# Thirty weight loads of 1 MB in pairs, as 2 MB transfers with rows of 16384 bytes, in an eight-core decoder block

## The chip, the cores and the metric

One Trainium2 chip, all 8 NeuronCores. Each core computes its own 64 of the 512 positions and reads every weight itself; the cores exchange nothing. The time is the device time of the slowest core, in microseconds; a kernel's time is the median of its runs.

## The reference, cut

Everything is float32. One block of a decoder: attention over the 128 best keys of an indexer beside a gated linear recurrence, merged, and then an MLP.

```python
mod = silu(c) @ w_ada + b_ada                       # shift1, scale1, gate1, shift2, scale2, gate2
h = rms_norm(x, norm1_g) * (1 + scale1) + shift1
proj = h @ w_in                                     # queries, keys, values, gates
out_a = dsa_attention(...)
out_b = hgrn2_chunkwise(...)
merged = sigmoid(gate_a) * (out_a @ w_proj_a) + sigmoid(gate_b) * (out_b @ w_proj_b)
x = x + gate1 * (merged @ w_out)
h2 = rms_norm(x, norm2_g) * (1 + scale2) + shift2
y = square(relu(h2 @ w_mlp1 + b_mlp1)) @ w_mlp2 + b_mlp2      # 1024 -> 4096 -> 1024
x = x + gate2 * y
```

## The kernel before, in words

**Units.** All weights, about 90 MB, come to each core as 87 units. A unit is a tile of 128 partitions x 2048 floats: 8192 bytes in each partition, 1 MB in all, and it lies in memory as 128 rows one behind the other. The host puts the units into the order of their loading, `ORDER` (lines 55 to 73). There are four kinds. "ada" units are used by VectorE (line 481). "p1" and "p2" units are split into a high and a low part by ScalarE and VectorE and used by TensorE from the copies. "pe" units, numbered 0 to 52, are used by TensorE straight from the buffer (line 721, the helper through which nearly all matmuls go). pe 1 to 20 are the remaining projections; pe 21 to 52 (`E_MLP` = 21) are the MLP.

**Buffers.** There are 18 buffers of 8 KB a partition: 8 in a ring, and 10 more (`ADDED`, line 75) that come free while the kernel runs, in places where other tiles lay before. `ring_plan` (line 81) gives each unit of `ORDER` its buffer, the count of that buffer's loads so far, and the unit that was in it before: always the buffer that was filled longest ago. One buffer (`ONCE`) is filled a single time.

**Loading.** SyncE issues all unit loads in the order of `ORDER`, one DMA a unit, onto one queue (lines 266 to 280). Ahead of a load it waits until the unit before it in that buffer is used up (`used_up`, line 235): for a pe unit n, until TensorE's count `pe_used` is n. The wait holds up every load behind it. When a load has landed, the buffer's semaphore `loaded` rises by 16. The last unit, pe 52, comes as two halves of 512 KB, each with a semaphore of its own (lines 274 to 279), and after it SyncE waits only for the output.

**Use in the MLP.** `MLP` (line 104) names the order: up 0, up 1, down 0, up 2, down 1, up 3, down 2, down 3, with four units each. `unit_products` (line 732) waits for one unit's landing and issues eight matmuls of 512 columns, with 64 positions as the stationary side. Behind the first unit of a step come, where they are due, four transposes of an "up" result (line 1018); VectorE adds the bias and squares them. Down 3 ends with pe 52's halves. VectorE then turns the sums into the output with six operations (lines 710 to 716), and two DMAs write it.

Of the kernel before, what the change touches and what calls it, by code (L numbers as in the profile page):

```python
# [22 lines left out]
P = 128  # L23
# [24 lines left out]
UNIT = 2048  # L48
RING = 8
# [5 lines left out]
ORDER = []  # L55
# [8 lines left out]
E_MLP = E_OUT + N_OUT  # L64
N_PE = E_MLP + N_UP + N_DOWN
# [5 lines left out]
for _n in range(1, N_PE):  # L71
    ORDER += [("pe", _n)] + ([("ada", ADA_BEHIND[_n])] if _n in ADA_BEHIND else [])
AT = {u: n for n, u in enumerate(ORDER)}

ADDED = {("ada", 11): "x", ("pe", 0): "x", ("pe", 11): "splits", ("ada", 21): "splits", ("pe", 12): "splits", ("pe", 13): "splits",
         ("ada", 23): "kd", ("pe", 16): "f", ("pe", 18): "kd_nat", ("pe", 3): "decay"}
# [4 lines left out]
def ring_plan():  # L81

    slot, load, before, loads, oldest = [], [], [], [0] * (RING + len(ADDED)), 0
    for s, u in enumerate(ORDER):
        if s < RING:
            slot.append(s)
            before.append(None)
        elif u in ADDED:
            slot.append(RING + list(ADDED).index(u))
            before.append(None)  # L90
        else:
            if ORDER[oldest] == ONCE:
                oldest += 1
            slot.append(slot[oldest])
            before.append(ORDER[oldest])
            oldest += 1
        loads[slot[s]] += 1
        load.append(loads[slot[s]])
    return slot, load, before


SLOT, LOAD, BEFORE = ring_plan()

MLP = [("up", 0), ("up", 1), ("down", 0), ("up", 2), ("down", 1), ("up", 3), ("down", 2), ("down", 3)]


def hybrid_block(nc, xt, c, cols, consts, units, out):
    with ExitStack() as ctx:
# [3 lines left out]
        def place(name, offset, shape, dt=F32):  # L112
            return nc.alloc_sbuf_tensor_at(name, shape, dt, offset=base + offset)

        LATE = 64 * KB
        places = [8 * KB * i for i in range(RING)] + [128 * KB, 136 * KB] + [LATE + 8 * KB * i for i in range(4)] + [176 * KB, 152 * KB, 184 * KB, 184 * KB]
        ring = [place(f"ring{i}", at_, [P, UNIT]) for i, at_ in enumerate(places[:RING + len(ADDED)])]
        w_hi = place("w_hi", LATE, [P, SPLITS, UNIT // 2], F32R)
        w_lo = place("w_lo", LATE + 16 * KB, [P, SPLITS, UNIT // 2], F32R)
        h_hi = place("h_hi", LATE + 32 * KB, [P, KC, T], F32R)  # L120
# [35 lines left out]
        at = [M0]  # L156
# [34 lines left out]
        def sem(name):  # L191
            return ctx.enter_context(nc.semaphore(name))

        loaded = [sem(f"loaded{i}") for i in range(RING + len(ADDED))]
# [35 lines left out]
        def landed(kind, n):  # L230

            s = AT[kind, n]
            return SLOT[s], (loaded[SLOT[s]], 16 * LOAD[s])

        def used_up(kind, n):

            if kind == "ada":
                return ada_used, 2 * n + 2
            if kind == "p1":
                return p1_done, 2 * n + 2  # L240
            if kind == "p2":
                return wlo_ready, KC + 2 * n + 2
            return (pe_used, n) if n else (uq_done, 1)
# [16 lines left out]
        @block.sync  # L260
        def _(sp):
            sp.dma_start(c_row[:], c).then_inc(c_loaded, 16)
            sp.dma_start(col[:], cols).then_inc(col_loaded, 16)
            for j in range(4):
                sp.dma_start(xT[:, 2 * j:2 * j + 2].rearrange("p k t -> p (k t)"), xt[j]).then_inc(x_loaded[j], 16)
            for s, (kind, n) in enumerate(ORDER):
                if (kind, n) == ("ada", 7):
                    sp.dma_start(con[:], consts).then_inc(con_loaded, 16)
                if BEFORE[s]:
                    sp.wait_ge(*used_up(*BEFORE[s]))  # L270
                elif (kind, n) in ADDED:
                    sp.wait_ge(*region_free[ADDED[kind, n]])
                width = 2 * W1 if kind == "p1" else 1536 if (kind, n) == ("pe", 0) else UNIT
                if (kind, n) == ("pe", N_PE - 1):

                    for i in range(2):
                        w = slice(i * UNIT // 2, (i + 1) * UNIT // 2)
                        sp.dma_start(ring[SLOT[s]][:, w], units[s][:, w]).then_inc(last_loaded[i], 16)
                    break
                sp.dma_start(ring[SLOT[s]][:, 0:width], units[s][:, 0:width]).then_inc(loaded[SLOT[s]], 16)  # L280
            sp.wait_ge(y_ready, 1)
            sp.dma_start(out[:, 0:T // 2], y[:, 0:T // 2]).then_inc(written, 16)
            sp.wait_ge(written, 32)
# [14 lines left out]
        def _(act):  # L298
# [15 lines left out]
            def split_p2(j):  # L314
                n = KC + j
                s, there = landed("p2", j // 2)
                act.wait_ge(*there)

                if j < SPLITS:
                    act.wait_ge(p1_done, n - SPLITS + 1)  # L320
                elif j % 4 == 3:
                    act.wait_ge(f_done if j == 7 else v_done, 4)
                else:
                    act.wait_ge(p2_done, j - SPLITS + 1 - (j - SPLITS) // 4)
                a(w_hi[:, n % SPLITS], ring[s][:, 1024 * (j % 2):1024 * (j % 2) + 1024], ACT.Copy).then_inc(whi_ready, 1)  # L325

            for k in range(KC):
                s, there = landed("p1", k // 2)
                act.wait_ge(*there)
                if k >= SPLITS:  # L330
                    act.wait_ge(p1_done, k - SPLITS + 1)
                w0 = W1 * (k % 2)
                a(w_hi[:, k % SPLITS, 0:S1], ring[s][:, w0:w0 + S1], ACT.Copy).then_inc(whi_ready, 1)
                act.wait_ge(scaled_ready, k + 1)
                a(h_hi[:, k], xT[:, k], ACT.Identity, bias=SHIFT1[:, k:k + 1]).then_inc(hhi_ready, 1)  # L335
                a(h_own[:, k], xT[:, k, O0:T], ACT.Identity, bias=SHIFT1[:, k:k + 1]).then_inc(hown_ready, 1)
# [127 lines left out]
        def _(dve):  # L464
# [9 lines left out]
            def ada(n):  # L474

                s, there = landed("ada", n)
                dve.wait_ge(*there)
                for i in range(2):
                    f = n + KC * i if n < KC else 2 * n + i
                    w = ring[s][:, i * D:(i + 1) * D]  # L480
                    v.tensor_tensor_reduce(out=w, in0=w, in1=c_act[:], scale=1.0, scalar=col[:, V_BADA + f:V_BADA + f + 1],  # L481
                                           op0=ALU.mult, op1=ALU.add, accum_out=mod[:, f:f + 1]).then_inc(ada_used, 1)
# [655 lines left out]
```

## Time and profile before

| | us |
|---|---|
| three runs | 292.65, 294.29, 290.75 (median 292.65) |
| the profiled execution | 292.08 |
| its span, slowest core (core 7) | 290.3 |
| spans of the other seven cores | 286.0 to 289.5 |
| TensorE busy, of the span | 249.3 (86%) |
| VectorE busy | 170.2 (59%) |
| ScalarE busy | 77.4 (27%) |
| DMA queue q1, share of 16 engines | 95.4% |
| moved | 93.30 MB, mean 321 GB/s |

A span runs from a core's first instruction to its last. All times within a trace count from the span's start. TensorE's clock is granted in parts of 2.4 GHz; 0.50 is 1.2 GHz. A packet is what one DMA engine moves at a time; a load of 1 MB is 128 packets of 8192 bytes, 8 on each of the 16 engines, and 16 small ones that tell of the landing.

### The profile page before, as it was taken

What the parts mean: (1) busy time and instruction counts of PE and PEld (TensorE: products, weight loads), DVE (VectorE), ACT (ScalarE), POOL (GpSimd) and SP (SyncE); (2) the same over time, 40 slices, a digit from 0 to 9 for tenths busy, and PEclk for the clock granted to TensorE, in tenths of its full rate; (3) what the DMA queues carried; (4) which work ended last, traced back from release to release, by engine and by line L of the source; (5) the groups of instructions that cost most, each with busy time, mean ns of one, the idle gap of its engine ahead of it and who ended that gap; (6) DMA issues with size and microseconds to landing.
All of it is one profiled execution on the core that took longest, in us unless ns stands there. A gap on an engine that the chain in (4) does not pass through costs nothing.

```text
span 290.3 us, 3579 instructions; the slowest of 8 cores (286.0 to 290.3 us)
## 1 busy us (share of the span) xinstructions
PE 249.3 (86%) x1446; PEld 152.8 (53%) x1446; DVE 170.2 (59%) x319; ACT 77.4 (27%) x136; POOL 1.7 (1%) x10
## 2 busy tenths in 40 slices
PE   5229878799999999999988999999659999997754
PEld 1217656578888877888546853634233333323112
DVE  2978999965972799999999996500130130101004
ACT  5432242457215741400330007620210000002000
POOL 1000000000000000000000000000000000000000
PEclk9999999999977999999999999999958999999998
DMA  5999999999999999989799999999999999999992
GB/s 146 310 308 344 347 338 333 334 343 303 346 332 351 345 335 308 327 287 323 280 292 321 331 351 350 339 348 347 343 345 354 349 294 335 338 349 334 347 358 92
DMA packets 13842, 93.30 MB, mean 321 GB/s; under 512 B 1537, under 2 KB 2049, under 8 KB 3458
## 3 DMA queue, kind: packets, MB, share of 16 engines
q1 hardware_dynamic: 13682, 92.95, 95.4%
q8 instruction: 11, 0.18, 0.2%
q10 hardware_dynamic: 144, 0.13, 0.1%
q14 instruction: 5, 0.04, 0.1%
HBM read 92.81 MB, written 0.26 MB: 321 GB/s over the span
## 4 chain that ended last, share of the span: by engine, by line
PE 38%; DVE 36%; DMA 17%; issue 4%; ACT 3%; SPq 1%; DVEq 0%
PE bank L721 36%; DMA ring<-in_units 17%; DVE ring L481 13%; DVE score L605 4%; DVE top L604 4%; DVE w_lo L520 2%; DVE xT L535 2%; DVE h_lo L541 2%; ACT h_hi L335 2%; DVE decay L584 1%; DVE attn L628 1%; DVE kd L586 1%; DVE hg_qk L635 1%; DVE hg_ef L637 1%; PE bank L977 1%
## 5 line engine op out<-in xcount | busy, mean ns | idle before, releaser
L481 DVE CUSTOM_DVE_ANT_0 ring<-ring,c_act,col 128x1024 f32<-128x1024 f32 x48 | 59.6, 1280 | 1.4 <-DMA ring<-in_units 1.2
L721 PE MATMUL bank<-h_hi,w_hi 128*128 128x512 f32 x72 | 30.8, 428 | 10.7 <-DVE h_lo L541 10.7
L721 PE MATMUL bank<-ring,uT 128*64 128x512 f32 (+1 forms) x136 | 29.8, 574 | 6.9 <-DMA ring<-in_units 6.9
L721 PE MATMUL bank<-ring,h 128*64 128x512 f32 x128 | 30.7, 632 | 3.9 <-DVE h L688 3.2
L721 PE MATMUL bank<-h_lo,w_hi 128*128 128x512 f32 x72 | 29.5, 409 | 0.0
L721 PE MATMUL bank<-h_hi,w_lo 128*128 128x512 f32 x72 | 29.5, 409 | 0.0
L695 DVE TENSOR_TENSOR u_in<-bank,col 128x512 f32<-128x512 f32 x4 | 2.8, 691 | 45.4 <-PE bank L1018 45.4
L520 DVE TENSOR_TENSOR w_lo<-ring,w_hi 128x1024 fp32r<-128x1024 f32 (+1 forms) x20 | 21.1, 1058 | 9.6 <-ACT w_hi L325 8.6
L721 PE MATMUL bank<-ring,h_own 128*64 128x512 f32 (+2 forms) x160 | 26.4, 454 | 0.0
L721 PE MATMUL bank<-w_hi,h_hi 128*128 128x512 f32 x64 | 25.8, 404 | 0.0
L721 PE MATMUL bank<-w_hi,h_lo 128*128 128x512 f32 x64 | 25.0, 390 | 0.0
L721 PE MATMUL bank<-w_lo,h_hi 128*128 128x512 f32 x64 | 24.9, 389 | 0.0
L721 PEld LDWEIGHTS bank<-ring,uT 128*64 128x64 f32 x136 | 9.1, 136 | 25.0 <-issue 14.6
L721 PEld LDWEIGHTS bank<-h_hi,w_hi 128*128 128x128 f32 x72 | 14.6, 203 | 14.1 <-DVE w_lo L520 10.5
L721 PEld LDWEIGHTS bank<-ring,h 128*64 128x64 f32 x128 | 9.5, 146 | 23.4 <-issue 17.8
L721 PEld LDWEIGHTS bank<-ring,h_own 128*64 128x64 f32 x160 | 10.5, 136 | 13.3 <-issue 12.3
L721 PEld LDWEIGHTS bank<-h_hi,w_lo 128*128 128x128 f32 x72 | 14.4, 200 | 3.3
L721 PEld LDWEIGHTS bank<-h_lo,w_hi 128*128 128x128 f32 x72 | 14.6, 202 | 2.7
L455 ACT ACTIVATE u_sb<-bank 128x512 f32<-128x512 f32 x4 | 2.4, 598 | 47.9 <-PE bank L721 47.9
L325 ACT ACTIVATE w_hi<-ring 128x1024 fp32r<-128x1024 f32 x12 | 12.6, 1059 | 4.0 <-PE bank L721 4.0
L721 PEld LDWEIGHTS bank<-w_lo,h_hi 128*128 128x128 f32 x64 | 12.0, 188 | 2.9 <-issue 0.5
L721 PEld LDWEIGHTS bank<-w_hi,h_hi 128*128 128x128 f32 x64 | 12.0, 188 | 2.9 <-issue 0.5
(208 smaller groups left out, 306.0 us busy)
## 6 DMA issues: line engine op xcount, KB each, us to landing
ring<-in_units SPq DMA_DIRECT2D x81, 1024.0 KB, 19.9
ring<-in_units SPq DMA_DIRECT2D x4, 900.0 KB, 18.3
xT<-in_xt SPq DMA_DIRECT2D x4, 512.0 KB, 8.0
ring<-in_units SPq DMA_DIRECT2D x2, 512.0 KB, 30.5
ring<-in_units SPq DMA_DIRECT2D x1, 768.0 KB, 12.8
out<-y SPq DMA_DIRECT2D x1, 128.0 KB, 1.7
out<-y ACTq DMA_DIRECT2D x1, 128.0 KB, 1.8
col<-in_cols SPq DMA_DIRECT2D x1, 124.5 KB, 2.7
```

Source lines behind the costliest of these rows:

```text
L325: a(w_hi[:, n % SPLITS], ring[s][:, 1024 * (j % 2):1024 * (j % 2) + 1024], ACT.Copy).then_inc(whi_ready, 1)
L335: a(h_hi[:, k], xT[:, k], ACT.Identity, bias=SHIFT1[:, k:k + 1]).then_inc(hhi_ready, 1)
L481: v.tensor_tensor_reduce(out=w, in0=w, in1=c_act[:], scale=1.0, scalar=col[:, V_BADA + f:V_BADA + f + 1], op0=ALU.mult, op1=ALU.add, accum ...
L520: v.tensor_tensor(w_lo[:, n % SPLITS, 0:width], src, w_hi[:, n % SPLITS, 0:width].bitcast(F32), ALU.subtract).then_inc(wlo_ready, 1)
L535: v.scalar_tensor_tensor(out=xT[:, k], in0=xT[:, k], scalar=A1[:, k:k + 1], in1=bank[0][:], op0=ALU.mult, op1=ALU.mult).then_inc(scaled_re ...
L541: v.scalar_tensor_tensor(out=h_lo[:, k], in0=xT[:, k], scalar=SHIFT1[:, k:k + 1], in1=h_hi[:, k].bitcast(F32), op0=ALU.add, op1=ALU.subtra ...
L584: step(v.tensor_tensor_scan(rev(decay, n - 1), rev(fT, n), ones[:, 0:1].to_broadcast([P, n]), 1.0, ALU.mult, ALU.min))
L586: step(v.tensor_tensor(kd[:, b, 0:O0], kd[:, b, 0:O0], decay[:, b, 0:O0], ALU.mult))
L604: step(v.max(top8[:], score[:]))
L605: step(v.match_replace(score[:], top8[:], score[:], TAKEN))
L628: v.copy_predicated(attn[OWN:P], lvl[OWN:P, (l + 1):(l + 2)].to_broadcast([OWN, BH, OWN]), heads_of(bank[1 + (l + 1) % 2][OWN:P, 0:BH * OW ...
L721: return nc.tensor.matmul(out_, lhsT, rhs, start=start, stop=stop, skip_group_check=True)
```

## The change

The loads of pe 21 to pe 50 go in 15 pairs. The two units of a pair lie side by side in memory as one block of 2 MB in which each partition's row of the second unit follows its row of the first (the host does this), and two buffers that are neighbours in a partition take them as one tile of 16384 bytes a partition. Eight such neighbours are named in `NEIGHBOURS`; one buffer of the ring is in none. Up to pe 20 the plan is as before. A pair takes the neighbours whose later load is the oldest, waits until both units before it are used up, and tells of its landing with one semaphore, that of the first buffer, for both units. pe 51 and pe 52 are loaded singly as before, pe 51 into the buffer that is in no pair, pe 52 in its two halves.

```diff
+        if ORDER[s + 1] == ("pe", E_MLP):
+            break
+
+    signal, at = list(slot), {t: n for n, t in enumerate(slot)}
+    for s in range(len(slot), len(ORDER) - 2, 2):
+        a, b = min(NEIGHBOURS, key=lambda ab: max(at[ab[0]], at[ab[1]]))
+        loads[a] += 1
+        before += [(ORDER[at[a]], ORDER[at[b]]), None]
+        slot += [a, b]
+        signal += [a, a]
+        load += [loads[a]] * 2
+        at[a], at[b] = s, s + 1
+    for s in range(len(ORDER) - 2, len(ORDER)):
+        a = min((t for t in at if t != RING + len(ADDED) - 1), key=lambda t: at[t])
+        loads[a] += 1
+        before.append((ORDER[at[a]],))
+        slot.append(a)
+        signal.append(a)
+        load.append(loads[a])
+        at[a] = s
+    return slot, load, before, signal
+
+
+NEIGHBOURS = ((0, 1), (2, 3), (4, 5), (6, 7), (8, 9), (10, 11), (12, 13), (14, 16))
...
+        for a, b in NEIGHBOURS:
+            wide[a] = place(f"wide{a}", places[a], [P, 2 * UNIT])
+            ring[a], ring[b] = wide[a][:, 0:UNIT], wide[a][:, UNIT:2 * UNIT]
...
-            return SLOT[s], (loaded[SLOT[s]], 16 * LOAD[s])
+            return SLOT[s], (loaded[SIGNAL[s]], 16 * LOAD[s])
...
                 if BEFORE[s]:
-                    sp.wait_ge(*used_up(*BEFORE[s]))
+                    for load in BEFORE[s]:
+                        sp.wait_ge(*used_up(*load))
...
+                if kind == "pe" and E_MLP <= n < N_PE - 2:
+                    if (n - E_MLP) % 2 == 0:
+                        pair = units[s:s + 2].rearrange("a p w -> (a p w)").rearrange("(p w) -> p w", p=P)
+                        sp.dma_start(wide[SLOT[s]][:], pair).then_inc(loaded[SIGNAL[s]], 16)
+                    continue
...
+    for s in range(AT["pe", E_MLP], AT["pe", N_PE - 2], 2):
+        units[s:s + 2] = units[s:s + 2].transpose(1, 0, 2).reshape(2, P, UNIT).copy()
```

The pairs and what they wait for, worked out from the plan: pe 21, 22 for pe 9 and ada 20; 23, 24 for pe 11 and ada 21; 25, 26 for pe 12 and 13; 27, 28 for pe 10 and ada 22; 29, 30 for pe 14 and 15; 31, 32 for ada 23 and pe 18; 33, 34 for pe 17 and 19; 35, 36 for pe 20 and 8; 37, 38 for pe 21 and 22; and so on in twos, up to 49, 50 for pe 33 and 34. pe 51 waits for pe 16, pe 52 for pe 35.

## Rows read from the trace of the kernel before

**Rows 1.** The page: DMA share in 40 slices (tenths), and the queue of the loads.
```profile
DMA  5999999999999999989799999999999999999992
...
q1 hardware_dynamic: 13682, 92.95, 95.4%
```

**Rows 2.** Windows: us, its length, busy time by engine, PE clock, DMA share, GB/s.
```profile
140.00:150.00 10.00, 10.00 (x53) 4.64 (x52) 9.55 (x21) 2.68 (x5) 0.56 (x2) 1.00 0.85 274
...
230.00:240.00 10.00, 10.00 (x50) 3.44 (x48) 2.49 (x5) 0.60 (x1) 0.00 (x0) 1.00 0.98 307
```

**Rows 3.** The chain that ended last, from 250 us: start, us, what.
```profile
250.64 32.23 DMA ring<-in_units
...
284.96 0.70 DVE y L710
...
287.67 0.42 DVE y L716
```

**Rows 4.** Packets: core 7 in 200:270, core 7 in 283:285.4, core 5 in 279:282.
```profile
DMA packets 3266, 23.77 MB, mean 340 GB/s; under 512 B 367, under 2 KB 367, under 8 KB 367
...
q1 hardware_dynamic: 3263, 23.73, 99.5%
...
DMA packets 122, 0.42 MB, mean 174 GB/s; under 512 B 20, under 2 KB 20, under 8 KB 122
...
q1 hardware_dynamic: 122, 0.42, 42.7%
...
DMA packets 207, 0.75 MB, mean 251 GB/s; under 512 B 23, under 2 KB 23, under 8 KB 207
...
q1 hardware_dynamic: 207, 0.75, 85.4%
```

**Rows 5.** Single loads: issue (ns, start us) and its landing, us from the issue.
```profile
L280 SPq DMA_DIRECT2D ring<-in_units x1: 327/327/327, 169.4 to 169.4; - x1
...
DMA to landing us min/median/max: 18.0/18.0/18.0
...
L280 SPq DMA_DIRECT2D ring<-in_units x1: 327/327/327, 179.8 to 179.8; - x1
...
L280 SPq DMA_DIRECT2D ring<-in_units x1: 1574/1574/1574, 204.4 to 204.4; - x1
...
DMA to landing us min/median/max: 31.4/31.4/31.4
...
L280 SPq DMA_DIRECT2D ring<-in_units x1: 328/328/328, 221.9 to 221.9; - x1
...
L280 SPq DMA_DIRECT2D ring<-in_units x1: 3010/3010/3010, 247.6 to 247.6; - x1
...
DMA to landing us min/median/max: 32.0/32.0/32.0
```

**Rows 6.** TensorE's timeline from 255 us: start, us, matmuls, [idle before <- releaser].
```profile
254.83 5.32 PE L721 MATMUL bank<-ring,h 128*64 128x512 f32 x24
260.85 1.94 PE L721 MATMUL bank<-ring,h 128*64 128x512 f32 x8 [0.70 <-DMA ring<-in_units]
...
268.23 1.94 PE L721 MATMUL bank<-ring,uT 128*64 128x512 f32 x8 [1.53 <-DMA ring<-in_units]
...
279.63 1.94 PE L721 MATMUL bank<-ring,uT 128*64 128x512 f32 x8 [0.82 <-DMA ring<-in_units]
282.91 3.66 PE L721 MATMUL bank<-ring,uT 128*64 128x512 f32 x24 [1.34 <-DMA ring<-in_units]
```

**Rows 7.** TensorE's waits in 216:283: us in total, times, longest.
```profile
PE bank L721 <- DMA ring<-in_units: 7.6, 8, 1.5
```

**Rows 8.** Windows around a fall of the clock, and one near the end.
```profile
206.90:210.30 3.40, 1.23 (x10) 0.99 (x10) 1.38 (x2) 1.32 (x2) 0.00 (x0) 1.00 1.02 337
...
216.00:220.50 4.50, 4.49 (x12) 1.42 (x14) 0.00 (x0) 0.00 (x0) 0.00 (x0) 0.50 0.99 344
...
276.00:280.00 4.00, 2.31 (x10) 0.77 (x12) 0.00 (x0) 0.00 (x0) 0.00 (x0) 1.00 1.03 363
```

More of the change, by code:

```diff
@@ L94, in ring_plan @@
             slot.append(slot[oldest])
-            before.append(ORDER[oldest])
+            before.append((ORDER[oldest],))
             oldest += 1
@@ L98, in ring_plan @@
         load.append(loads[slot[s]])
-    return slot, load, before
-SLOT, LOAD, BEFORE = ring_plan()
+        if ORDER[s + 1] == ("pe", E_MLP):
[19 more added lines that the diff above has]
+NEIGHBOURS = ((0, 1), (2, 3), (4, 5), (6, 7), (8, 9), (10, 11), (12, 13), (14, 16))
+SLOT, LOAD, BEFORE, SIGNAL = ring_plan()
 MLP = [("up", 0), ("up", 1), ("down", 0), ("up", 2), ("down", 1), ("up", 3), ("down", 2), ("down", 3)]
@@ L116, in hybrid_block @@
         places = [8 * KB * i for i in range(RING)] + [128 * KB, 136 * KB] + [LATE + 8 * KB * i for i in range(4)] + [176 * KB, 152 * KB, 184 * KB, 184 * KB]
-        ring = [place(f"ring{i}", at_, [P, UNIT]) for i, at_ in enumerate(places[:RING + len(ADDED)])]
+        ring = [None] * (RING + len(ADDED))
+        wide = {}
+        for a, b in NEIGHBOURS:
+            wide[a] = place(f"wide{a}", places[a], [P, 2 * UNIT])
+            ring[a], ring[b] = wide[a][:, 0:UNIT], wide[a][:, UNIT:2 * UNIT]
+        for i in (15, 17):
+            ring[i] = place(f"ring{i}", places[i], [P, UNIT])
         w_hi = place("w_hi", LATE, [P, SPLITS, UNIT // 2], F32R)
```

## The prediction

> **What bounds the kernel now.** I read the page's slices first. The row of the DMA engines stands at 9 in all slices but the first, the last and two in the middle; queue q1, the unit loads, has the engines for 95.4% of the span [rows 1]. No engine is that full. The span is that of core 7, 290.3 us; the profiled execution took 292.08 us, so 1.8 us lie around the span, and it is 0.57 us under the median of the runs shown, 292.65. Then the windows: the one place where the engines ran clearly short of work is 140 to 150 us (share 0.85), before any load of the MLP is issued; in 230 to 240 us their share was 0.98 although they moved only 307 GB/s [rows 2]. Last the chain from 250 us on: a load that is issued at 250.64 and lands 32.23 us later, then eight matmuls, then six VectorE operations up to 288.09 [rows 3]. So the end is set by when the stream of loads ends, plus about 5 us behind it. TensorE waited for loads eight times in the MLP, 7.6 us together, never over 1.5 us [rows 7]: it has caught up with the stream by then and takes each unit when it lands. A change helps if it makes the stream shorter, and hurts if it makes it longer, leaves a hole in it, or leaves TensorE more to do behind the last landing.
>
> **Part 1: fewer, larger transfers.** 15 issues of some 0.33 us on SyncE's queue go [rows 5]. Price nothing: SyncE runs ahead. The load whose landing ends TensorE's wait near the end was issued 32 us before, and the issues themselves then take 3.0 us each, which is the queue not accepting more [rows 5]. If that cover were gone, the price would be a third of a microsecond for each load. Fifteen completions less: the same queue moved 3263 packets in 70 us with a share of 99.5%, 367 of them the small ones that tell of a landing [rows 4]; there is no gap at a transfer's end to be saved.
>
> **Part 2: rows of 16384 bytes.** This is the one step that the trace doesn't show, and the largest. A packet of 8192 bytes took 0.995 x 16 x 70 / (3263 - 367) = 0.385 us. What is it made of? In the last 2.4 us of core 7's stream, packets of 4096 bytes (the two half loads) took 0.427 x 16 x 2.4 / (122 - 20) = 0.161 us, so 8192 bytes need 0.322 us at most when nothing disturbs them, and 0.063 us of each packet is waiting. On core 5 the same half loads took 0.854 x 16 x 3 / (207 - 23) = 0.223 us a packet: again 0.062 us of waiting, on half the bytes [rows 4]. Read so, the wait goes with the packet and not with the bytes. The 30 loads make 30 x 8 = 240 packets on each engine; with rows twice as long it would be 120, and 120 x 0.063 = 7.6 us would be saved. That is one end. The other reading: what disturbs is other traffic on the same memory, all cores stream at once, and then the total is shared whatever the size of the pieces; the first one to use smaller pieces only gets a smaller share of it. Then the saving is nothing, as every core makes the same change at the same time. A loss can't be excluded either: in 230 to 240 us full engines moved 307 GB/s against 340 over 200 to 270 us [rows 2, 4]; if longer pieces made this bad spell the rule, 30 x 3.08 us (1 MB at 340 GB/s) would grow by 340/307, 10 us. I take zero. It is nearest to the rows, because 4096-byte packets meet a neighbour with other packets only at the very end, on some cores, and because no row has long packets beside long packets.
>
> On the memory's limit, the Trainium skill's page "HBM Reference" (Specifications) says that two cores share one stack and that about 358 GB/s fall to each. By that figure the 340 GB/s could rise by at most 5.3%, and the end of 7.6 us would shrink to an estimate of 92.4 x (1 - 340/358) = 4.6 us. The sum goes by the rows above.
>
> **Part 3: a pair waits for two buffers.** I followed the new plan through the used-up times. Each pair leaves when the later of its two buffers is free, and the other waits behind it on SyncE's queue are all for loads too; nobody else waits for SyncE there. What matters is whether the stream still has work. The first pair (pe 21, 22) goes out when pe 9 is used, at 179.8, when pe 22 went out before; the load ahead of it, issued at 169.4, lands 18.0 us later, at 187.4: 7.6 us of cover. The pair pe 37, 38 needs pe 22 used, at 221.9; the load ahead (pe 36) was issued at 204.4 and landed 31.4 us later, at 235.8: 13.9 us of cover [rows 5]. All others were gone through in the same way, and the smallest cover of the 15 is the 7.6 us. Price nothing, as long as the stream isn't 7 us faster than now. The one buffer that no pair uses costs nothing by the same cover.
>
> **Part 4: the first of a pair waits for the second's bytes.** It becomes usable one load later, 3.08 us. Up to pe 42 both have landed before TensorE comes. From pe 43 on TensorE is at the stream's heels, and this is where the time could go. Two units of eight matmuls take 2 x 1.70 us (24 matmuls in 5.32, eight in 1.94 [rows 6]: 3.38 for 16). Pair by pair: pe 43 and 44 from 260.85 (instead of 258.3 for pe 43), pe 45 and 46 from 268.2, pe 47 and 48 and then pe 49 and 50 at their own later landings, the last pair from 279.63 [rows 6], when the later of them landed before too (247.6 + 32.0 = 279.6 [rows 5]). Done with those at 279.63 + 3.4 = 283.03. pe 51, still a load of its own, is there at 282.87 and was begun at 282.91 [rows 3, 6]. So it begins 0.12 us later, and the six VectorE operations behind it, back to back from 284.96 on [rows 3], all move by 0.12 us. The two half loads behind aren't touched. Had the pairing gone on to the last two loads, the price would have been up to another 3 us. The eight waits of at most 1.5 us become four of some 2.4, 2.5, 1.2 and 2.3 us; the sum is nearly the same.
>
> **The sum:** 292.08 + 0 + 0 + 0 + 0.12 = 292.2 for the profiled execution; with the 0.57 us between it and the median, 292.8 us. Ends of the unknown: -7.6 us and +10 us.
>
> **Rival 1, the wait goes with the packet:** the stream ends 7.6 us sooner and TensorE, with 7.6 us of waits for loads in all, could just follow it: 292.65 - 7.6 = 285 us. For it: the two equal waits, 0.063 and 0.062 us. Against it: the second row is the end of one core's stream. Half of the effect would give 289. The Trainium skill has a stronger form: "DMA: Bandwidth & Descriptors" (Anatomy of one DMA, Bandwidth) gives each transfer some 2.0 us of fixed cost, which merging 30 into 15 would save, 30 us if nothing overlapped, and puts 1 MB at 78% and 16 MB at 97% of the peak. With that the trace doesn't agree: the engines' share is 99.5% [rows 4] with some ten loads under way, so a fixed cost is hidden. Chance 0.22, 0.19 of it over 1%.
>
> **Rival 2, slower, TensorE's clock falls in the longer waits.** In 206.9 to 210.3 us TensorE was busy for 1.23 of 3.4 us; from then on it was granted 0.50 (1.2 GHz), and still had that for 4.5 us after it was fully busy again, from 216.0 to 220.5 [rows 8]. The new waits before pe 45 and pe 49 leave it about as little to do over such a stretch. If it falls ahead of pe 49, four and a half microseconds at half speed cost 2.2 us, and all of it reaches the end: 292.8 + 2.2 = 295.0; low to the end, the 4 x 1.7 us of work left would take twice as long, and it would be 299.6. It decides only in that one wait: a fall before pe 45 is absorbed by the next wait. Against it: with waits up to 1.5 us the clock stayed at 1.00 [rows 8]. The Trainium skill's "TensorE: Matmul & The Clock Gate" (Part 1: The HAM clock gate) says that half rate is the default and activity releases it, which is the rival's reason. Chance 0.11, half of it over 1%.
>
> **Rival 3, long rows move slower** (unevenly filled engines, or the memory serving them worse): up to +10 us, 303; a third of it is likelier, 296. Chance 0.06.
>
> **Rival 4, the change doesn't do what it says:** the long rows are cut into packets of 8192 bytes again. Then part 2 is void, the rest holds, 292.8 us. Chance 0.08.
>
> **How the numbers follow.** The forecast has 0.53, with a range of its own of 290.9 to 294.4, about the scatter of the runs shown. 1% of this time, 2.9 us, is about what a measurement of this kernel can tell from no change. Faster: 0.19 and 0.03 for scatter, 0.22. Slower: 0.05 + 0.05 and 0.03 for scatter, 0.13. The rest, 0.65, is within 1%. The range reaches into rival 1 as far as 5 us and into rival 2 as far as its first price: 288.0 to 296.0, and leaves out some 0.12 below and 0.07 above.
>
> **What the changed profile would show.** Issues: 15 of 2048 KB. Packets over 8192 bytes, or not (rival 4). GB/s from 187 us on: 340 as before (forecast), 360 or more (rival 1), under 330 (rival 3). No slice with a DMA share under 0.95 after 180 us (part 3). Waits of TensorE for loads: four over 1 us between 258 and 280 us and none before the last single load (part 4). Granted clock 1.00 from 221 us to the last matmul, or 0.50 at 280 us (rival 2). I would be wrong if a hole opened in the stream that the used-up times of before don't show, or if the rate moved by over 3%.

## The result and the profile after

The changed kernel took 293.78 us (median of 22 runs, 292.38 to 306.7) and the kernel before, beside it, 293.0 us (22 runs). The ratio is 1.005 with a 95% interval of 1.0029 to 1.007: a loss of about half a per cent, or 1.5 us (0.005 x 293.0). The quotient of the two medians is only 1.003, or 0.8 us. The ratios here and below leave out slow runs, in which the cores of a die show a lower clock and take some per cent longer, such as the one of 306.7 us. The loss lies within the 1% that the prediction counts as no change, and 1.0 us above the forecast of 292.8. The profiled execution took 293.44 us with a span of 291.6 us, so 1.8 us lie around the span, as before. Here core 4 ends last.

First the page of after, as in [rows 1]: the share of the DMA engines and TensorE's clock in 40 slices, all packets, the queue of the loads, and the issues of pairs (count, KB each, median us to landing).
```profile
PEclk9999999999977999999999999999958999998979
DMA  6999999999999999999899999999999999999971
...
DMA packets 11682, 93.30 MB, mean 320 GB/s; under 512 B 1297, under 2 KB 1809, under 8 KB 3218
...
q1 hardware_dynamic: 11522, 92.95, 94.8%
...
wide<-in_units SPq DMA_DIRECT2D x15, 2048.0 KB, 23.3
```
The same 92.95 MB go in 11522 packets instead of 13682. Fewer by 2160: 30 MB in packets of 16384 bytes instead of 8192 are 30 x 128 / 2 = 1920 fewer, and 15 completions of 16 small packets are 240. So the long rows really are long packets, and no slice after the middle has a hole. The clock has a 7 near the end that the kernel before did not show there.

Now the stream. These are core 4's packets in 200 to 270 us, which answer to the first part of [rows 4].
```profile
DMA packets 1648, 24.01 MB, mean 343 GB/s; under 512 B 182, under 2 KB 182, under 8 KB 182
...
q1 hardware_dynamic: 1645, 23.97, 99.9%
```
A packet of 16384 bytes takes 0.999 x 16 x 70 / (1645 - 182) = 0.765 us, which is 0.382 us for 8192 bytes, against 0.385 before. The rate is 343 GB/s against 340 (core against core; another core of the kernel before, in a later run, showed 336). Nothing was won and nothing lost. The mean time over the cores at which the last load landed shows the same: 283.40 us after, 283.34 before. So does the time in which the stream moved from its 60th to its 90th MB, the stretch in which nearly all pairs lie: 87.7 us after and 88.1 before, in the mean of the eight cores.

The chain that ended last, from 239.90 us on (start, us, what), answers to [rows 3]:
```profile
244.28 34.93 DMA wide<-in_units
...
279.35 6.87 PE bank L754 x24
...
286.31 0.70 DVE y L743
...
289.01 0.43 DVE y L749
```
It is the same chain, with a pair where a single load stood. But 24 matmuls stand behind the landing where eight stood. What they are tells TensorE's timeline of core 4, to be read against [rows 6]: start, us, matmuls, [idle before <- releaser].
```profile
261.34 5.35 PE L754 MATMUL bank<-wide,h 128*64 128x512 f32 x16 [2.68 <-DMA wide<-in_units]
...
272.95 3.65 PE L754 MATMUL bank<-wide,uT 128*64 128x512 f32 x16 [0.91 <-DMA wide<-in_units]
279.35 5.14 PE L754 MATMUL bank<-wide,uT 128*64 128x512 f32 x16 [2.74 <-DMA wide<-in_units]
284.30 1.90 PE L754 MATMUL bank<-ring,uT 128*64 128x512 f32 x8
286.02 1.91 PE L754 MATMUL bank<-wide,uT 128*64 128x256 f32 x16
```
The row at 279.35 is the last pair, pe 49 and 50: 16 matmuls in 5.14 us, where 16 took 3.65 us at 272.95. Behind it pe 51 (the eight at 284.30) and the half loads (the 16 at 286.02) have no idle time before them: their bytes were there. In the kernel before TensorE still waited 1.34 us for pe 51 [rows 6]. The windows of core 4 say why the 16 were slow (columns as in [rows 2]; the last but two is the clock, then DMA share and GB/s):
```profile
224.00:250.00 26.00, 26.00 (x126) 8.95 (x124) 3.91 (x8) 1.79 (x3) 0.00 (x0) 1.00 1.00 340
276.00:279.30 3.30, 0.60 (x4) 0.00 (x0) 0.00 (x0) 0.00 (x0) 0.00 (x0) 0.95 0.96 321
279.35:282.40 3.05, 3.05 (x8) 1.08 (x10) 0.00 (x0) 0.00 (x0) 0.00 (x0) 0.50 0.90 371
282.40:286.00 3.60, 3.60 (x18) 1.23 (x16) 0.00 (x0) 0.00 (x0) 0.00 (x0) 1.00 0.08 32
```
TensorE was busy for 0.60 us of the 3.3 before the pair, and then worked at 0.50 (1.2 GHz) for three microseconds, fully busy, before it had 1.00 again. (The fall itself came at 279.0 us, which is why the window before shows 0.95.) This is rival 2, in the place that the prediction named. On core 0, whose span is only 0.3 us shorter, the same pair after a wait of nearly the same length kept the full clock:
```profile
280.49 3.65 PE L754 MATMUL bank<-wide,uT 128*64 128x512 f32 x16 [2.46 <-DMA wide<-in_units]
283.94 1.92 PE L754 MATMUL bank<-ring,uT 128*64 128x512 f32 x8
285.66 1.93 PE L754 MATMUL bank<-wide,uT 128*64 128x256 f32 x16
```
Yet here too nothing waits behind the pair.

Since the loss is small and sits in one place, I measure that place on every core: the **tail**, the time from the landing of the last half load to the end of the last matmul. In the kernel before it is 1.13 to 1.23 us on all eight cores: TensorE has nothing left over and works off the last bytes as they land. Anything above that is a backlog.

| kernel | tail, mean of 8 cores | cores 0 to 7 |
|---|---|---|
| before | 1.16 us | 1.13 to 1.23 |
| after | 2.05 us | 1.7, 1.8, 1.17, 1.47, 3.73, 3.45, 1.49, 1.6 |

### The profile page after: what moved, and what is told of

The parts are those of the page before. It is cut to its first block, busy times and chain, and to the rows that moved or that the text cites. A ratio compares the mean times of both kernels' runs of the same rounds, so it can differ in the third digit from the quotient of the medians.

```text
span 291.6 us, 3579 instructions; the slowest of 8 cores (287.1 to 291.6 us)
## 1 busy us (share of the span) xinstructions
PE 252.5 (87%) x1446; PEld 154.1 (53%) x1446; DVE 170.1 (58%) x319; ACT 77.3 (27%) x136; POOL 1.7 (1%) x10
## 3 DMA queue, kind: packets, MB, share of 16 engines
q1 hardware_dynamic: 11522, 92.95, 94.8%
## 4 chain that ended last, share of the span: by engine, by line
PE 37%; DVE 36%; DMA 18%; issue 4%; ACT 3%; SPq 1%; DVEq 0%
PE bank L754 35%; DMA wide<-in_units 18%; DVE wide L514 13%; DVE score L638 4%; DVE top L637 4%; DVE w_lo L553 2%; DVE xT L568 2%; DVE h_lo L574 2%; ACT h_hi L368 2%; DVE decay L617 1%; DVE attn L661 1%; DVE kd L619 1%; DVE hg_qk L668 1%; DVE hg_ef L670 1%; PE bank L1010 1%
## 5 line engine op out<-in xcount | busy, mean ns | idle before, releaser
L514 DVE CUSTOM_DVE_ANT_0 wide<-wide,c_act,col 128x1024 f32<-128x1024 f32 x48 | 59.6, 1280 | 2.0 <-DMA wide<-in_units 1.8
L754 PE MATMUL bank<-wide,h 128*64 128x512 f32 x128 | 32.6, 665 | 5.9 <-DVE h L721 3.2
L754 PE MATMUL bank<-wide,uT 128*64 128x512 f32 (+1 forms) x128 | 29.1, 595 | 3.7 <-DMA wide<-in_units 3.7
L553 DVE TENSOR_TENSOR w_lo<-wide,w_hi 128x1024 fp32r<-128x1024 f32 (+1 forms) x20 | 21.1, 1058 | 8.5 <-ACT w_hi L358 8.4
L754 PE MATMUL bank<-wide,h_own 128*64 128x512 f32 (+2 forms) x152 | 24.9, 447 | 0.0
L754 PEld LDWEIGHTS bank<-wide,h 128*64 128x64 f32 x128 | 9.8, 152 | 26.9 <-issue 19.6
L754 PEld LDWEIGHTS bank<-wide,uT 128*64 128x64 f32 x128 | 9.3, 143 | 20.5 <-issue 18.4
L754 PEld LDWEIGHTS bank<-wide,h_own 128*64 128x64 f32 x152 | 9.9, 136 | 12.2 <-issue 11.5
L358 ACT ACTIVATE w_hi<-wide 128x1024 fp32r<-128x1024 f32 x12 | 12.6, 1058 | 4.0 <-PE bank L754 4.0
```

The costliest lines, as they stand in the source:

```text
L553: v.tensor_tensor(w_lo[:, n % SPLITS, 0:width], src, w_hi[:, n % SPLITS, 0:width].bitcast(F32), ALU.subtract).then_inc(wlo_ready, 1)
L754: return nc.tensor.matmul(out_, lhsT, rhs, start=start, stop=stop, skip_group_check=True)
```

## The experiments

**The theory after the result.** The stream is as before. The loss is TensorE's backlog behind the last pair, in two terms: (a) both units are started only when the second has landed, and pe 51 lands before the 16 matmuls are done; (b) on some cores the clock is at 0.50 during them. The rival theories: the loss comes from the long rows or the large transfers themselves, or from the plan of the buffers, in which a load waits for two. The tail can judge only the first theory. A stream that became longer would leave it as it is, and has to be looked for in the time of the last landing.

The times below are ratios to the kernel before, run beside on the same chip, with 95% intervals. Three chips were used; the kernel before took 296.55, 296.98 and 297.04 us on them, so microseconds of different chips are not compared, only ratios and tails. Each kernel has one profile, of one of its executions.

### The waits alone: e2_lump

The kernel before, with its 1 MB transfers and its plan. Only TensorE waits for both units of a pair.
```diff
 pe.wait_ge(*there)
+if E_MLP <= n < N_PE - 2 and (n - E_MLP) % 2 == 0:
+    pe.wait_ge(*landed("pe", n + 1)[1])
```


> The kernel before, all its transfers of 1 MB and its plan of buffers untouched; TensorE alone waits for both units of a pair (pe 21 and 22, and so on to 49 and 50) before it begins the first. Clock theory: this is all that costs, so ratio 1.003 to 1.007, with granted clock 0.50 somewhere between 255 and 285 us on most cores. Stream theory: the loads are as before, only 0.1 us of later start remains, ratio 0.999 to 1.002.

Measured: 1.0091 (1.0055 to 1.0127), more than the 1.003 to 1.007 that I expected. The tail is 3.13 us in the mean, and 5.17, 4.42, 3.36 and 3.97 us on cores 0, 1, 3 and 4, which show the clock of 0.50 over the last pair. Cores 0 and 1 also had a clock of 0.81 from 267 us to the end, apart from that pair; without these two the mean is 2.57 us. TensorE's timeline of core 4:
```profile
276.43 3.65 PE L721 MATMUL bank<-ring,uT 128*64 128x512 f32 x16 [2.08 <-DMA ring<-in_units]
282.12 8.79 PE L721 MATMUL bank<-ring,uT 128*64 128x512 f32 x40 [2.03 <-DMA ring<-in_units]
```
The last row is the pair, pe 51 and the half loads in one piece, without a wait; at full clock it is 3.65 + 1.92 + 1.93, less overlap, 7.1 us from start to end (core 0 of after: 280.49 to 287.59). So a loss at least as large is there with no long row, no 2 MB transfer and no new plan in the kernel.

### The plan alone: e3_plan, and once more as e3b_plan_again

The changed kernel's plan and buffers, but each load is again 1 MB, with rows of 8192 bytes and a semaphore of its own, so that TensorE takes each unit when it lands.
```diff
 loads[a] += 1
+loads[b] += 1
...
-signal += [a, a]
-load += [loads[a]] * 2
+signal += [a, b]
+load += [loads[a], loads[b]]
...
-pair = units[s:s + 2].rearrange("a p w -> (a p w)").rearrange("(p w) -> p w", p=P)
-sp.dma_start(wide[SLOT[s]][:], pair).then_inc(loaded[SIGNAL[s]], 16)
```


> The changed kernel's plan (neighbouring buffers, one wait for two used-up buffers) with every unit as a 1 MB transfer and a semaphore of its own, issued one behind the other. Clock theory: TensorE takes each unit as it lands, the clock stays at 1.00 after 225 us, ratio 0.998 to 1.002. Stream theory, if the plan is at fault: DMA share under 0.95 in some window after 180 us and ratio 1.004 or more.

Measured: 1.0048 (1.0029 to 1.0067), which would put the whole loss on the plan. The profile shows no cause for it: the tails are 1.18 us in the mean as before, the share of the DMA engines 0.97 to 1.01 from 176 to 285 us, the clock 1.00 after 222 us on all cores. The profiled execution was long through one core: core 1 had a span of 297.1 us, and its stream ended at 292.2 us when the other seven ended between 286.0 and 290.0. That doesn't explain the ratio, since all ten executions took 297.3 us or more and five different cores were the slowest in them, twice each. So I ran the same kernel again on another chip.

> The plan alone (1 MB transfers, one wait for two buffers) a second time, since it came out at 1.0048 with the clock at 1.00 and no long waits, which the clock theory doesn't hold. If that was the scatter of which core of eight comes last: 0.998 to 1.002. If the later issue of the loads costs something of its own: 1.003 to 1.006 again.

Measured: 0.9994 (0.9967 to 1.0021), tails again 1.18 us. Two timings of one and the same kernel, on two chips, lay 0.5% apart, with intervals that do not meet. What set them apart stays open. A ratio on one chip can therefore be off by more than its interval says, and what follows from ratios alone has to be read with that in mind. That the plan costs nothing rests on the landings rather: the whole change, plan and long rows together, left the last landing where it was on two chips, at 283.40 us against 283.34 (after), and at 287.82 against 288.10 (c1 against c0 below), in the mean of eight cores.

### Pairs only where TensorE is behind: e4_pairs_to_42

```diff
+PAIRED = 43
-for s in range(len(slot), len(ORDER) - 2, 2):
+for s in range(len(slot), AT["pe", PAIRED], 2):
...
-if kind == "pe" and E_MLP <= n < N_PE - 2:
+if kind == "pe" and E_MLP <= n < PAIRED:
```


> Pairs of 2 MB for pe 21 to 42 alone (11 pairs), single loads from pe 43 on, where TensorE has caught up with the stream. Clock theory: the waits stay short, the clock stays at 1.00 to the end, ratio 0.998 to 1.002, though 22 of 30 loads are still long. Stream theory: 22/30 of the loss stays, ratio 1.003 to 1.004. If long rows save anything, it would show here: under 0.998.

Measured: 0.9995 (0.9973 to 1.0017). Eleven transfers of 2 MB with rows of 16384 bytes cost nothing and bring nothing. The tails are 1.2 us on six cores and 1.96 on the two that show a clock of 0.81 there, 1.38 in the mean.

### Only the last pair taken apart: e8_pairs_to_48

The same edit with `PAIRED = 49`: 14 of 15 pairs remain, pe 49 and pe 50 are single loads.

> Fourteen of the fifteen pairs stay; pe 49 and 50 are loaded singly, so the last long wait of TensorE is gone, and nothing fills the others. Clock theory: ratio 0.998 to 1.002. If the loss comes in equal parts from every long transfer or from the plan, 14/15 of it stays: 1.004 to 1.005.

Measured: 0.9983 (0.9952 to 1.0015), tails 1.21 us on all cores. On core 0, TensorE's timeline:
```profile
278.71 3.65 PE L755 MATMUL bank<-wide,uT 128*64 128x512 f32 x16 [1.89 <-DMA wide<-in_units]
...
286.76 3.66 PE L755 MATMUL bank<-wide,uT 128*64 128x512 f32 x24 [0.55 <-DMA wide<-in_units]
```
The waits ahead of the earlier pairs are there, and the clock still fell behind some of them (at 248 to 272 us), but TensorE waits again just before the last units, so all of it is absorbed. The whole backlog in the tail came from one pair of fifteen.

### Both kernels once more: c0_before_again and c1_after_again

> The kernel before against itself, for a profile of it on this chip and for how far apart two equal kernels come out. Every theory: ratio 0.998 to 1.002, granted clock 1.00 from 225 us to the last matmul on all eight cores. If it comes out at 1.003 or more, the 1.0048 of the run with the plan alone tells nothing.

> The changed kernel on the same chip as the next two. Ratio 1.003 to 1.007 as before. Clock theory: granted clock 0.50 between 250 and 285 us on most cores. Stream theory: the last landing is 1 us or more later than in the kernel before on the mean of the eight cores.

Measured: the kernel before 1.0008 (0.9983 to 1.0032), tails 1.18 us; the changed kernel 1.0059 (1.0029 to 1.0088), tails 3.13 us (3.95, 2.27, 2.27, 5.2, 3.82, 2.24, 1.78, 3.51). The loss repeats on another chip, and rival 2 took place on four cores here, against two in the profile of after. TensorE's timeline of core 3 of the changed kernel, the slowest, and its windows:
```profile
277.33 3.65 PE L754 MATMUL bank<-wide,uT 128*64 128x512 f32 x16 [1.50 <-DMA wide<-in_units]
283.87 6.60 PE L754 MATMUL bank<-wide,uT 128*64 128x512 f32 x16 [2.89 <-DMA wide<-in_units]
290.29 1.90 PE L754 MATMUL bank<-ring,uT 128*64 128x512 f32 x8
```
```profile
283.00:287.00 4.00, 3.13 (x8) 1.12 (x10) 0.00 (x0) 0.00 (x0) 0.00 (x0) 0.50 0.60 238
```
Here the pair took 6.60 us instead of 3.65, 3.0 us at the price of 0.50. The kernel before has one fall too in this call, on core 2 at 265.3 to 268.7, after a wait of 2.1 us:
```profile
264.21 2.62 PE L721 MATMUL bank<-ring,h 128*64 128x512 f32 x8 [2.08 <-DMA ring<-in_units]
```
It cost nothing at the end (that core's tail is as short as the others'), and waits came after it. Run e5 below shows a fall over the last units, without a wait after it, that cost next to nothing either.

### Filling the waits: e1_fill (missed), e1b_fill_short

To part term (a) from term (b), TensorE is given matmuls to do ahead of the pairs at its heels, to see whether the clock then stays. Their result is read by nobody. The order and the waits of everything else stay.
```diff
+def fill(k):
+    for _ in range(k):
+        mm(bank[4][0:OWN, :], h2[:, 0], h2[:].rearrange("p k t -> p (k t)"), True, True)
+FILL = {43: 8, 45: 8, 47: 3, 49: 8}
...
+fill(FILL.get(E_MLP + 4 * m + q, 0))
 unit_products(...)
```


> The changed kernel with 27 extra matmuls whose result nobody reads: eight ahead of pe 43, 45 and 49 and three ahead of pe 47, in TensorE's waits for the pairs. Clock theory (the waits for a pair let TensorE's clock fall to 0.50, and where that reaches pe 49 and 50 on the slowest core it costs up to 1.7 us): the clock stays at 1.00 on all eight cores from 225 us to the end, the eight matmuls of a unit take 1.94 us everywhere, and the time is that of before, ratio 0.998 to 1.002. Stream theory (the 2 MB transfers or the plan of buffers make the stream of loads longer by 1 to 1.5 us): the last landing stays where it is in the changed kernel and the ratio stays at 1.005, clock or no clock. If the extra work itself is in the way, up to 1.007.

Measured: 1.0507 (1.0471 to 1.0542), 5% slower. I had taken one filling product for one short matmul. It is two, of 0.41 us each, as core 2 shows:
```profile
292.35 6.60 PE L754 MATMUL bank<-h 128*64 128x512 f32 x15
```
Some 6.6 us of filling in a wait of 2.5 us stand in the way of the pair. The run says nothing on the question. The second attempt had a quarter of it: `FILL = {43: 2, 45: 2, 47: 1, 49: 2}`.

> The first filling was four times too long: one product is two matmuls of 0.41 us, not one of 0.2, so it stood in the way for 6.6 us in a wait of 2.5. Here 14 matmuls: 4 (1.65 us) ahead of pe 43, 45 and 49, and 2 (0.83 us) ahead of pe 47. Clock theory: the clock stays at 1.00 from 225 us on on all cores, and at least half of the loss goes, ratio 0.999 to 1.003, and under that of the changed kernel in this call. Stream theory: the same ratio as the changed kernel.

Measured: 0.9985 (0.9958 to 1.0012), against 1.0059 (1.0029 to 1.0088) for the changed kernel in the same call; the intervals do not meet, though after e3 a distance of 0.7% is a hint and not a proof. TensorE's timeline of core 5 (the slowest) and its windows:
```profile
281.45 1.88 PE L754 MATMUL bank<-h 128*64 128x512 f32 x4
285.05 3.65 PE L754 MATMUL bank<-wide,uT 128*64 128x512 f32 x16 [1.72 <-DMA wide<-in_units]
288.53 1.89 PE L754 MATMUL bank<-ring,uT 128*64 128x512 f32 x8
```
```profile
262.00:280.00 18.00, 16.51 (x70) 5.51 (x68) 1.38 (x2) 1.68 (x3) 0.00 (x0) 1.00 0.99 327
280.00:290.00 10.00, 8.28 (x36) 2.61 (x34) 0.00 (x0) 0.00 (x0) 0.00 (x0) 1.00 0.48 173
```
No core shows 0.50 from 262 us on. I had expected 1.00 from 225 us; there are still falls at 247 to 262 us, ahead of the first filled wait, without effect on the end. The tails are 1.17 to 2.17 us, 1.85 in the mean. This is term (a) by itself: 1.85 - 1.16 = 0.7 us. The timing doesn't show that term: 0.9985 is no loss at all, and the upper end of its interval, 1.0012, is 0.4 us of 297. The wait of TensorE is the same length as before, only part of it is work; the loss shrank although nothing was waited for any less.

### Which wait: e6_fill_last and e6b_fill_early

`FILL = {49: 2}`, and the opposite, `FILL = {43: 2, 45: 2, 47: 1}`.

> The changed kernel with the filling in one wait alone, 4 matmuls (1.65 us) ahead of pe 49. If the clock costs only where it is low over the last pair: no stretch at 0.50 reaches pe 49 and 50, stretches between 250 and 280 us stay, and the ratio is 0.998 to 1.002. If every fall of the clock costs, or the filling of the other waits did the work: 1.003 to 1.006, as the changed kernel.

> The counterpart: the changed kernel with the filling ahead of pe 43 and 45 (4 matmuls each) and pe 47 (2), none ahead of pe 49. If the clock costs only over the last pair: half speed in pe 49 and 50 (units of 3.4 us instead of 1.7) on some cores, and the loss stays, ratio 1.003 to 1.006. If the earlier falls cost: 0.999 to 1.002.

Measured, filled ahead of pe 49 alone: 1.0021 (0.9989 to 1.0052), too wide to decide. Its profile does: no core has 0.50 over the last pair, while earlier falls stay on five cores. The tails are 1.92 to 2.20 us on six cores, 2.14 in the mean, and 3.52 and 4.12 on cores 6 and 7, which had a stretch at 0.81. Core 3:
```profile
281.34 1.88 PE L754 MATMUL bank<-h 128*64 128x512 f32 x4
283.03 3.65 PE L754 MATMUL bank<-wide,uT 128*64 128x512 f32 x16
```
Filled everywhere but there: the time was 0.9975 (0.9942 to 1.0008), from seven of twelve executions, where I had expected a loss; the median of all twelve is 297.3 us against 297.04, no loss either. The profile shows what I had expected: the clock of 0.50 over the last pair on four cores (2, 4, 5 and 7; cores 0 and 1 had a clock of 0.81 from 220 us on and are left aside), and a tail of 3.34 us in the mean of these six. Core 4:
```profile
281.68 5.26 PE L754 MATMUL bank<-wide,uT 128*64 128x512 f32 x16 [2.60 <-DMA wide<-in_units]
```
The profiled execution took 299.42 us, 2.1 us over the median of this kernel's runs, and is not one of the seven. So the profile is of one of its longer executions, and the timed ratio speaks against a loss. By the profiles the wait ahead of pe 49 decides; by the timing of this pair of experiments that is not shown.

### Shorter rows: e5_rows4096

The opposite of the change's other half: the kernel before, with pe 21 to 50 as rows of 4096 bytes. The two rows of a partition come from two places in memory, half a megabyte apart, so the run changes this too.
```diff
...
+halves_ = units[s].rearrange("p w -> (p w)").rearrange("(a p w) -> p a w", a=2, p=P)
+sp.dma_start(ring[SLOT[s]][:].rearrange("p (a w) -> p a w", a=2), halves_)
...
```


> The kernel before with the loads of pe 21 to 50 as 1 MB transfers whose rows are 4096 bytes (two for each partition, from two places in memory), so 480 packets on each engine instead of 240; nothing else. If the wait goes with the packet (rival 1 of the prediction): 240 x 0.063 = 15 us more, ratio 1.05. If the memory is shared by bytes: packets of 0.193 us, ratio 0.998 to 1.004, 4096-byte rows beside 4096-byte rows as good as 8192 beside 8192.

Measured: 1.0068 (1.004 to 1.0096), more than the 1.004 that I expected at most if only the bytes count, and far from 1.05. The packets of core 1 in 200 to 270 us, and the same of the kernel before in this call (core 5) and of the changed kernel (core 3):
```profile
DMA packets 5874, 22.66 MB, mean 324 GB/s; under 512 B 349, under 2 KB 349, under 8 KB 5871
...
q1 hardware_dynamic: 5871, 22.62, 99.2%
```
```profile
DMA packets 3221, 23.52 MB, mean 336 GB/s; under 512 B 353, under 2 KB 353, under 8 KB 353
...
q1 hardware_dynamic: 3217, 23.46, 99.5%
```
```profile
DMA packets 1596, 23.27 MB, mean 332 GB/s; under 512 B 175, under 2 KB 175, under 8 KB 175
...
q1 hardware_dynamic: 1594, 23.25, 99.9%
```
With 4096-byte packets one takes 0.992 x 16 x 70 / (5871 - 349) = 0.201 us, twice that is 0.402. In the same way 8192 bytes took 0.389 us in the kernel before and 0.394 in the changed one, one core each. If each packet had a wait of 0.063 us of its own, 30 x 8 more packets per engine would have cost 15 us, 1.05. It was about 2 us: the stretch of the stream from its 60th to its 90th MB took 91.42 us where it takes 89.25 in the kernel before, in the mean of eight cores: 2.2 us for 240 added packets on each engine, 9 ns each. In the changed kernel it took 89.18, so 120 packets fewer saved 0.1 us. Rival 1 is refuted from this side too. The two rows of [rows 4] that gave its 0.063 us came from the last microseconds of two cores' streams.

Core 7 of this run, where every unit is waited for singly, shows a fall over pe 49 and 50 (the 0.50 lasted from 284.7 to 288.1 us):
```profile
284.37 8.79 PE L725 MATMUL bank<-ring,uT 128*64 128x512 f32 x40 [2.02 <-DMA ring<-in_units]
```
```profile
284.70:288.10 3.40, 3.40 (x10) 1.08 (x8) 0.00 (x0) 0.00 (x0) 0.00 (x0) 0.50 0.81 277
```
TensorE waited for nothing from there on, and yet its tail is 1.26 us, as short as the others'. It had begun pe 49 when that unit landed, 7.5 us ahead of the last landing, and in that time it made up for the slow matmuls. In the changed kernel it begins pe 49 only 4.8 to 6.3 us ahead (after and c1) of the last landing, and nothing is left to make up with. So the price of a fall depends on the waits and slack that are left behind it, which the pairing itself takes away.

### All of them

| kernel | ratio (95%) | tail, mean | cores with 0.50 over pe 49, 50 |
|---|---|---|---|
| after | 1.005 (1.0029 to 1.007) | 2.05 us | 2 |
| c1, after again | 1.0059 (1.0029 to 1.0088) | 3.13 | 4 |
| e2, waits alone | 1.0091 (1.0055 to 1.0127) | 3.13 (2.57 on the six cores without 0.81) | 4 |
| e1b, short filling | 0.9985 (0.9958 to 1.0012) | 1.85 | 0 |
| e6, filling at the last | 1.0021 (0.9989 to 1.0052) | 2.56 (2.14 on the six cores without 0.81) | 0 |
| e6b, filling elsewhere | 0.9975 (0.9942 to 1.0008) | 3.34 (six cores) | 4 |
| e8, 14 pairs | 0.9983 (0.9952 to 1.0015) | 1.21 | 0 |
| e4, 11 pairs | 0.9995 (0.9973 to 1.0017) | 1.38 | 0 |
| e3 and e3b, plan alone | 1.0048 (1.0029 to 1.0067), 0.9994 (0.9967 to 1.0021) | 1.18, 1.18 | 0 |
| c0, before again | 1.0008 (0.9983 to 1.0032) | 1.18 | 0 |
| e5, rows of 4096 | 1.0068 (1.004 to 1.0096) | 1.20 | 1 |

The mean tail of the changed kernel's two profiles is 2.59 us, 1.43 over before; the timed losses are 0.005 x 293.0 = 1.5 and 0.0059 x 297 = 1.8 us. The mean tail is about as large as the timed loss, and the last landing did not move. No version beats the kernel before with an interval that excludes 1.

## Why the prediction held, and which step was mis-sized

**The bound** (the stream and what lies behind it) was read rightly: the chain after is the same, and every edit whose effect could be traced acted through one of these two.

**Part 1, fewer transfers, nothing:** held. e4 and e8 still have 11 and 14 transfers of 2 MB and lie at 0.9995 and 0.9983.

**Part 2, long rows, nothing:** held. 343 GB/s against 340, and 0.382 us for 8192 bytes against 0.385; on the second chip 332 against 336, and 0.394 against 0.389. Neither end (-7.6 us, +10 us) was near. The reason given, that every core streams at once and the total is shared, agrees with e5, where rows of half the size cost 2.2 us and not 15, but no run shows the sharing itself.

**Part 3, waiting for two buffers, nothing:** held. The first pair was issued at 180.0 us, the load ahead of it landed at 169.6 + 17.1 = 186.7 us, a cover of 6.7 us where 7.6 were forecast; the share in 224 to 250 us is 1.00. The plan alone came out at 1.0048 and 0.9994 (e3, e3b), which doesn't decide; the last landing, unmoved in after and in c1, does.

**Part 4, the first of a pair waits for the second's bytes, 0.12 us:** this is the step that failed, in its size. The mechanism and the place are as described, and the first price, on the one core where I worked it out, follows from its rows: 3.4 us of work against 3.3 us until pe 51 lands. But that core had the widest gap of the eight. Over all cores of before the gap is 2.81 us in the mean, and down to 2.45 (core 2):
```profile
277.58 1.94 PE L721 MATMUL bank<-ring,uT 128*64 128x512 f32 x8 [1.42 <-DMA ring<-in_units]
280.03 3.66 PE L721 MATMUL bank<-ring,uT 128*64 128x512 f32 x24 [0.52 <-DMA ring<-in_units]
```
The work on a pair is 3.45 us (283.94 - 280.49, core 0 of after). With it this costs 3.45 - (280.03 - 277.58) = 1.0 us there, and 0.6 in the mean; e1b measured 0.7. In the changed kernel's own profiles the cores whose clock stayed at 1.00 over the last pair had tails of 1.54 us (six cores of after) and 2.14 us (four cores of c1), 0.4 and 1.0 us over before. Their pe 51 landed 3.09 and 2.56 us behind the pair, which against 3.45 us leaves 0.4 and 0.9. The core that ends last need not be the one that did before. The forecast of "none before the last single load" held for this very reason: TensorE has no wait left there, it is late. The forecast of four waits over 1 us missed on core 4: ahead of the four pairs it shows 2.68, none, 0.91 and 2.74 us. A fall of the clock at 262 us had made TensorE late for the second.

**Rival 1** (0.22) fell by the rate of after and by e5. The Trainium skill's stronger form, in "DMA: Bandwidth & Descriptors" (Bandwidth), where larger transfers reach a larger share of the peak, has no support either in the queue of this kernel: 343 GB/s with 2 MB against 340 with 1 MB. Its figures are for transfers that GpSimd issues while the other core of the pair is idle; here SyncE issues them, and all eight cores stream.

**Rival 2** (0.11) came true on part of the cores, with its place and nearly its price: 1.5 us (core 4 of after) to 3.0 us (core 3 of c1), where 2.2 was forecast. The other half of its description, that a fall ahead of an earlier pair is absorbed, held in e8 and e1b. I gave it too little, since "waits of up to 1.5 us left the clock at 1.00" was evidence for the old waits, not for the new ones of up to 3.3 us. What decides it on one core and not on the next is open: waits of 2.46 us (core 0 of after) and 2.85 us (core 2 of c1) did not bring it, 2.03 us (core 4 of e2) did. "Granted clock 1.00 from 221 us" missed.

**Rival 3** fell by the rate of after. **Rival 4** fell by the count of packets.

So the time came out within the range, since two small losses, one mis-sized at 0.12 us and one put aside as a rival, add to 1.5 us of 293. On average over cores they are 0.7 us for the backlog and, from 2.59 less 1.85 us, another 0.7 us for the clock. This split is an estimate from one profile of each kernel.

**What stays open.** That the loss comes from TensorE's waiting for whole pairs is shown by e2, which has nothing else of the change and lost 0.9%, beside e4 on the same chip, with eleven long pairs and no loss. How it divides into backlog and clock is shown by tails alone. The timings don't settle it: e1b against c1 speaks for the clock, but by 0.7%, where one and the same kernel scattered by 0.5% between chips; e1b and e6b show no loss though their profiles have a backlog; and e6b's ratio speaks against the clock's part.

## What to carry to other kernels

If a queue of loads is always full, ask of a larger transfer not what it does to the queue but what waits for its last byte: merging two loads makes the consumer start the first one a load later, and here that cost only where it is at the heels of the stream and no wait is left behind. Keep the last loads small and single; how many to keep follows from the work on one merged load against the time until the next lands, read on every core, not on the slowest one. A wait that grows past those in the trace is also a new condition for TensorE's clock, and a fall is harmless only if enough waits or slack are left behind it.

## What the runs showed of the hardware that I had not expected

Row size hardly mattered while all cores streamed: on one chip 8192 bytes took 0.402 us in rows of 4096, 0.389 in rows of 8192 and 0.394 in rows of 16384, and the same 30 MB took 91.42, 89.25 and 89.18 us. TensorE's clock fell from 1.00 to 0.50 around single waits of 1.9 to 3.4 us in the MLP. Over the last pair this came on 2 to 4 of 8 cores of one execution of after, c1, e2 and e6b, and the price was 1.5 us (3.05 us at 0.50, core 4 of after) to 3.0 us (core 3 of c1). With single loads it fell as well, after waits of 2.0 to 2.1 us (core 2 of c0, core 7 of e5), and cost next to nothing. And one kernel, timed beside the kernel before on two chips, came out at 1.0048 and 0.9994.
